# Between two blocks: who scales x and how TensorE turns it, a gate multiply on GpSimd, a four-slot weight ring and three held weight tiles

### Which function is being tuned?

```python
def rmsnorm(x, g):
    y = xf * lax.rsqrt(jnp.mean(xf * xf, axis=-1, keepdims=True) + EPS)
    return y * g
def modulate_in(x, g_pre, mod, j):
    return rmsnorm(x, g_pre) * (1.0 + mod[:, :, 3 * j + 1]) + mod[:, :, 3 * j]
def gated_residual(x, out, g_post, mod, j, weight):
    return x + weight * mod[:, :, 3 * j + 2] * rmsnorm(out, g_post)
def ffn_sublayer(x, mod, j, g_pre, g_post, w13, w2):
    a, g = jnp.split(modulate_in(x, ...) @ w13, 2, axis=-1)
    return gated_residual(x, (silu(g) * a) @ w2, g_post, mod, j, 0.5)
```

### What was edited?

The diagonal matrix is gone. VectorE writes x times 1/rms into a copy (`norm_x`), and TensorE turns it with `transpose` against the identity; the turn of the last tile is issued inside `first_units`. The second half of the output is evicted to a tile of its own (`ub`), from which ScalarE squares and GpSimd multiplies with the gate. The output weights go through four half slots instead of two, three of the last weight tiles are loaded and split during the first column half and held, and the next block's first weight splits, the evictions of the first half, the gate tile and the late modulation jobs have other places in the order. The order of the matmuls is the same.

```diff
-                    for k in range(KD):
-                        last = mm(TR[t % 2][:, k, :], X[:, t, k::KD], diag[:, t % 2, :], start=True, stop=True)
+                for k in range(KD):
+                    last = nc.tensor.transpose(TR(s, t)[:, k, :], part[:, t, k::KD], ident[:])
...
# first_units (TensorE)
+                        if s and h == 0 and r == 1:
+                            turn_x(s, NT - 1)
...
# split (ScalarE): two units further ahead
-                need(act, pe_unit, n - 1 + i * per)
+                need(act, pe_unit, (n - 3 if u >= 2 else n - 1) + i * per)
...
# boundary (ScalarE)
-                for q in range(NT + 3):
+                for q in range(NT + 2):
+                    if 1 <= q <= NT and s < len(SUBS):
+                        square_x(s, q - 1)
                     if s and q < NT:
                         square_out(s - 1, 1, q)
-                    if 1 <= q <= NT and s < len(SUBS):
-                        square_x(s, q - 1)
-                    if q >= 3 and s < len(SUBS):
-                        modulate(s, q - 3)
-                        if q == 6:
-                            split(plan[s][0]["nin"] + 1)
+                        if q == NT - 1 and s < len(SUBS):
+                            split(plan[s][0]["nin"])
+                    if q == NT and s < len(SUBS):
+                        split(plan[s][0]["nin"] + 1)
+                    if q >= 2 and s < len(SUBS):
+                        modulate(s, q - 2)
...
# GpSimd
+            def gate_second_half(s, t):
+                pool.wait_ge(out_evac, plan[s][-1]["oe"] + NT + t + 1)
+                pool.tensor_tensor(part[:, t, 512:D], ub[:], G[:, cond(t), 512:D], ALU.mult).then_inc(gated_rest, 1)
...
             for s, kind in enumerate(SUBS):
                 for q in range(NT + 1):
                     if s and q < NT:
+                        gate_second_half(s - 1, q)
                         post_r(s - 1, q)
                     if q:
                         pre_r(s, q - 1)
...
# VectorE
+            def norm_x(s, t):
+                dve.wait_ge(r_pre, NT * s + t + 1)
+                V.tensor_scalar(part[:, t, :], X[:, t, :], rms[:, 0, t:t + 1], None, ALU.mult).then_inc(xn_ok, 1)
...
             def boundary(s):
-                for q in range(NT + 4):
+                for q in range(NT + 3):
                     if s and q < NT:
+                        if q:
+                            dve.wait_ge(ssq_post, NT * (s - 1) + q)
+                            dve.wait_ge(gated_rest, NT * (s - 1) + q)
                         evac(plan[s - 1][-1], 1, q)
-                    if s and 1 <= q <= NT:
-                        gate_second_half(s - 1, q - 1)
-                        add_out(s - 1, q - 1)
-                    if q >= 4 and s < len(SUBS):
-                        split_h(s, q - 4)
-                        if q == 7:
-                            split(plan[s][0]["nin"] + 1)
+                    if q >= 3 and s < len(SUBS):
+                        split_h(s, q - 3)
+                    if 1 <= q <= NT and s < len(SUBS):
+                        norm_x(s, q - 1)
+                    if s and q == NT - 1 and s < len(SUBS):
+                        split(plan[s][0]["nin"])
+                    if s and q < NT:
+                        add_out(s - 1, q)
+                    if q == NT and s < len(SUBS):
+                        split(plan[s][0]["nin"] + 1)
...
# out_phase (VectorE)
+                    if final and u == 4:
+                        gate_tile(s)
+                    if final and 5 <= u < 5 + HELD:
+                        split_held(s, u - 5)
+                    z, r = divmod(u - 1, 3)
+                    if r < 2 and 0 <= z < late:
+                        job_half(ph, jobs + z, r)
+                    if u == K + 2:
                         for t in range(NT):
                             evac(ph, 0, t)
```

More of the change, by code:

```diff
@@ L194, in build @@
         assert conv_at + 2 * (TOK + 16) * 4 <= end
[L196 removed]
+        h_mod = at("h_mod", [P, KD, TOK], where["hT_lo"])
+        ub = at("out_half", [P, 512], where["u_tmp"])
         ada0 = at("ada_first", [P, PRO, KD, MODW], arena)
[L199 to L200 removed]
+        adab0 = at("ada_bias_first", [2, PRO * MODW], where["hT_hi"])
+        mrow0 = at("mod_row_first", [2, PRO, MODW], where["hT_hi"] + PRO * MODW * 4)
         assert arena + PRO * KD * MODW * 4 <= end
@@ L207, in build @@
         red = at("mod_parts", [P, 2, JOBS_MAX * JB], j0 + (KD + 4) * JW * 4)
-        assert j0 + (KD + 4) * JW * 4 + 2 * JOBS_MAX * JB * 4 <= end
+        held_at = j0 + (KD + 4) * JW * 4 + 2 * JOBS_MAX * JB * 4
+        held_hi = at("held_hi", [P, HELD, 512], held_at, F32R)
+        held_lo = at("held_lo", [P, HELD, 512], held_at + HELD * 2048, F32R)
+        held_raw = at("held_raw", [P, HELD, 512], held_at + HELD * 2048)
+        assert held_at + 2 * HELD * 2048 <= end
         FT = at("featT", [P, 20, TOK], arena)
+        mix = at("mix_act", [P, 2, 2, 4, TOK], arena, F32R)
         a1 = arena + 20 * TOK * 4
@@ L345, in inv, with out_units @@
             return ph["iv"][n % 2] + (n - first) // 2 + 1
+        def out_units(ph):
+            K, H = ph["k"], ph["held"]
+            low = K - min(TAIL, K) if H else K
+            return [(d, k) for d in range(2) for k in range(K) if not (d == 1 and low <= k < low + H)]
+        half_of = lambda u: slice(4 * (u // 2 % 2), 4 * (u // 2 % 2) + 4)
         OR = lambda ph, d, t: (ph["oe"] // NT + d) * (NT - 1) + t + 1
@@ L456, in load_in, with load_out @@
                         load_job(ph, -1, i)
[L458 to L469, removed]
+            def load_out(s, w, row0, ph, u0=0):
+                for u, (d, k) in enumerate(out_units(ph)):
+                    if u < u0:
+                        continue
+                    n = ph["nout"] + u
+                    jobs, late = ph.get("jobs", 0), ph.get("late", 0)
+                    z, r = divmod(u - 1, 3)
+                    if r == 0 and 0 <= z < late:
+                        load_job(ph, jobs + z)
+                    sp.wait_ge(w_lo_ok, n - 1)
+                    dma(raw[:, n % 2, 0:4, :].rearrange("p a b -> p (a b)"),
+                        w[row0 + k * P:row0 + (k + 1) * P, d * 512:(d + 1) * 512]).then_inc(w_loaded[n % 2], 16)
+                    i = u - 3
+                    if 0 <= i < ph["held"]:
+                        if i == 0:
+                            sp.wait_ge(act_ready, ph["ar"] + ph["k"])
+                            need(sp, pe_unit, ph["nin"])
+                        k = ph["k"] - min(TAIL, ph["k"]) + i
+                        dma(held_raw[:, i, :], w[row0 + k * P:row0 + (k + 1) * P, 512:D]).then_inc(held_loaded[i], 16)
             done = None
@@ L552, in _ @@
                         load_cols(s + 1)
[L553 to L557, removed]
+                        load_out(s, ab_w_out[0], 0, ph, 1)
             for t in range(NT):
@@ L600, in three, with turn_x @@
                 return mm(out, a_lo, b_hi, start=False, stop=final)
[L602 to L610, removed]
+            def turn_x(s, t):
+                pe.wait_ge(xn_ok, NT * s + t + 1)
+                if s:
+                    oe = plan[s][0]["oe"]
+                    if t == 0:
+                        pe.wait_ge(out_evac, oe - NT)
                         if plan[s - 1][-1].get("jobs"):
                             pe.wait_ge(mrow_ok, plan[s - 1][-1]["bt"] + 1)
-                    if t >= 2:
-                        pe.wait_ge(hmod_ok, NT * s + t - 1)
-                    for k in range(KD):
-                        last = mm(TR[t % 2][:, k, :], X[:, t, k::KD], diag[:, t % 2, :], start=True, stop=True)
-                    last.then_inc(xT_ok, 1)
+                    if t in (1, 3):
+                        pe.wait_ge(out_evac, oe - NT + (1 if t == 1 else NT))
+                if t >= 2:
+                    pe.wait_ge(hmod_ok, NT * s + t - 1)
+                for k in range(KD):
+                    last = nc.tensor.transpose(TR(s, t)[:, k, :], part[:, t, k::KD], ident[:])
+                last.then_inc(xT_ok, 1)
             def unit_half(p, h, width=P):
@@ L656, in in_unit @@
                 last.then_inc(pe_unit, 1)
[L658 to L686, removed]
@@ new lines, in out_phase, with weights, bank_free @@
+            def out_phase(s, ph, a_hi, a_lo):
+                K, units = ph["k"], out_units(ph)
+                final = ph["held"] > 0
+                low = K - min(TAIL, K)
+                of = {dk: u for u, dk in enumerate(units)}
+                def weights(d, k, bank, t):
+                    tok = slice(t * P, (t + 1) * P)
+                    if (d, k) in of:
+                        u = of[d, k]
+                        p = (ph["nout"] + u) % 2
+                        b_hi, b_lo = (z[:, p, half_of(u), :].rearrange("p a b -> p (a b)") for z in (w_hi, w_lo))
+                    else:
+                        b_hi, b_lo = held_hi[:, k - low, :], held_lo[:, k - low, :]
```

(127 more changed lines are left out.)

75 lines of the change are left out of this document (40 added, 35 removed).

### Where does the old version spend its time?

One profiled execution on the slowest core, in us unless ns is written; L12 is line 12 of the kernel. 1 busy time (PEld: TensorE's weight loads), 2 busy tenths in 40 slices (PEclk: granted clock), 3 DMA queues, 4 the chain that ended last, 5 costly groups with the idle time before them and its releaser, 6 DMA issues.

```text
span 2937.2 us, 41468 instructions
## 1 busy us (share of the span) xinstructions
PE 2783.7 (95%) x15844; PEld 2545.8 (87%) x15844; DVE 1508.5 (51%) x2660; ACT 677.5 (23%) x1192; POOL 185.7 (6%) x245
## 2 busy tenths in 40 slices
PE   8999999899789978899999899999989998999997
PEld 5997997799667766899899699889979988998996
DVE  2885885622155554785587478533244434323333
ACT  3211111422132111411111231111142124111112
POOL 1000000200000021200000110000030012000002
PEclk9999999999855588999999999999989999999999
DMA  6543543222611002343454334322212221222222
GB/s 204 150 129 114 159 147 119 64 73 72 97 26 21 9 3 89 100 147 108 125 151 136 101 100 144 104 83 79 85 59 72 72 92 53 79 64 82 76 86 86
DMA packets 385469, 276.05 MB, mean 94 GB/s; under 512 B 49729, under 2 KB 351041, under 8 KB 385365
## 3 DMA queue, kind: packets, MB, share of 16 engines
q1 hardware_dynamic: 385366, 274.67, 31.9%
HBM read 266.88 MB, written 7.71 MB: 93 GB/s over the span
## 4 chain that ended last, share of the span: by engine, by line
PE 83%; DVE 8%; DMA 3%; ACT 2%; POOL 2%; issue 2%; SPq 1%; DVEq 0%; POOLq 0%; ACTq 0%
PE psum L654 51%; PE psum L598 6%; PE psum L600 6%; PE psum L599 6%; PE psum L616 3%; PE psum L623 3%; DVE mod_acc L1206 2%; PE psum L769 2%; PE psum L746 2%; PE psum L758 1%; DMA w_raw<-in_ab_w_out_dram 1%; DVE w_lo L1233 1%; DMA w_raw<-in_ffn_w_dram 1%; SPq L364 1%; ACT w_hi L902 1%
## 5 line engine op out<-in xcount | busy, mean ns | idle before, releaser
L1233 DVE TENSOR_TENSOR w_lo<-w_raw,w_hi 128x1024 fp32r<-128x1024 f32 (+1 forms) x437 | 423.3, 969 | 904.2 <-ACT w_hi L902 900.1
L654 PE MATMUL psum<-hT_hi,w_hi 128*128 128x320 f32 (+1 forms) x3472 | 792.3, 309 | 3.1 <-DVE part L1277 1.6
L654 PE MATMUL psum<-hT_hi,w_lo 128*128 128x320 f32 (+1 forms) x3472 | 790.9, 309 | 0.0
L654 PE MATMUL psum<-hT_lo,w_hi 128*128 128x320 f32 (+1 forms) x3472 | 790.9, 309 | 0.0
L902 ACT ACTIVATE w_hi<-w_raw 128x1024 fp32r<-128x1024 f32 (+1 forms) x437 | 372.7, 853 | 1213.6 <-PE psum L654 535.3
L654 PEld LDWEIGHTS psum<-hT_hi,w_hi 128*128 128x128 f32 (+1 forms) x3472 | 578.8, 187 | 6.0 <-DVE part L1277 2.9
L654 PEld LDWEIGHTS psum<-hT_lo,w_hi 128*128 128x128 f32 (+1 forms) x3472 | 579.5, 187 | 0.8
L654 PEld LDWEIGHTS psum<-hT_hi,w_lo 128*128 128x128 f32 (+1 forms) x3472 | 579.1, 187 | 0.8
L598 PE MATMUL psum<-w_hi,act_hi 128*128 128x512 f32 x960 | 384.3, 400 | 18.9 <-DVE w_lo L1233 18.9
L599 PE MATMUL psum<-w_lo,act_hi 128*128 128x512 f32 x960 | 381.2, 397 | 0.0
L600 PE MATMUL psum<-w_hi,act_lo 128*128 128x512 f32 x960 | 381.0, 397 | 0.0
(11 more groups left out here) (173 smaller groups left out, 2018.7 us busy)
## 6 DMA issues: line engine op xcount, KB each, us to landing
w_raw<-in_ffn_w_dram SPq DMA_DIRECT2D x176, 512.0 KB, 4.0
ada_raw<-in_ada_w_dram SPq DMA_DIRECT2D x128, 512.0 KB, 3.6
w_raw<-in_ffn_w_dram SPq DMA_DIRECT2D x176, 256.0 KB, 2.6
w_raw<-in_ab_w_in_dram SPq DMA_DIRECT2D x28, 512.0 KB, 4.1
w_raw<-in_sc_w_in_dram SPq DMA_DIRECT2D x24, 512.0 KB, 4.0
ada_first<-in_ada_w_dram SPq DMA_DIRECT2D x8, 1024.0 KB, 12.7
gate<-modulation SPq DMA_DIRECT2D x6, 1024.0 KB, 6.3
w_raw<-in_ab_w_out_dram SPq DMA_DIRECT2D x16, 256.0 KB, 2.8
```

Of the source, the lines that this page charges most:

```text
L654: last = mm(IN[p][0:width, h, 0:HT], a, b[:, k, h * HT:(h + 1) * HT], start=(k == 0 and a is hi and b is hT_hi), stop=(k == KD - 1 and a i ...
L1233: V.tensor_tensor(d_, a, b.bitcast(F32), ALU.subtract).then_inc(w_lo_ok, 1)
```

### How fast was the old version?

| what | before |
|---|---|
| time, median of 3 runs | 2936.88 us (2936.51 to 2937.87) |
| the profiled execution: its time, its span | 2938.99 us, 2937.2 us |
| busy PE / DVE / ACT / POOL | 95% / 51% / 23% / 6% of the span |
| chain that ended last | PE 83%, DVE 8%, DMA 3%, ACT 2%, POOL 2% |
| ScalarE modulation (L935), mean of one of eight | 499 ns |
| VectorE split of h for one tile (L1263, L1264) | 0.69 and 1.23 us |
| ScalarE square with its accumulator read, half tile / whole tile | 0.82 / 1.25 us |
| last boundary: first eviction begins, last residual add ends | 2919.94 us, 2934.15 us |
| window 2426 to 2465 us: PE busy, granted clock | 30.64 of 39 us, 0.87 |

### What was expected?

TensorE was taken to bound the blocks, and the engines feeding the turns to set the pace between them. Boundaries +20, end +7, start -8 and output phases -15 summed to +4: 2941 us, between 2918 and 2957.

### Did it help?

New time over old: 1.0149, so slower.

The changed kernel takes 2980.93 us (median of 4 runs, 2979.32 to 2981.35) against 2936.7 us: a ratio of 1.0149, 95% interval 1.0131 to 1.0166. It is 44 us slower.

What follows compares the result with a forecast made beforehand.

Steps and rivals of the forecast that it cites:

- the likeliest case: The whole kernel: slower than before, chance 0.41, against faster 0.33 and within 0.2% 0.26.
- The five boundaries: Between one block's last matmuls and the next block's first units: about 4 us lost at each of five, +20.
- the output phases: Output phases: the waits for low parts, 20.2 us, mostly go, as evictions and late jobs find a ring with slack, -15.
- The start: First block: turns no longer hold the first units; five of 3.9 us against three modulations of 4 us and a split, -8.
- The end: After the last block, without a next block: a tile takes 4.4 us instead of 2.9, +7.
- The cycle of a tile: Between blocks: each tile closes a loop through eviction, squares, GpSimd steps, scaling and add, 6 us with handoffs against 3.9 before.
- The gap before the first units: Between blocks: third tile of h ready 32.2 us after the first finished bank, where before it took 30.8.
- the turn inside: Between blocks: the turn placed inside the first units adds 1.2 us.
- the clock: Between blocks: TensorE, idle for most of the gap, should restart at the lower clock, estimated at 1.5 us.
- -23 us of gains: The sum's gains: -8 at the start and -15 in the output phases.
- +27 us of losses: The sum's losses: +20 at the five boundaries and +7 at the end.

### Why was the prediction wrong?

2941 us was forecast, with a range to 2957 and 0.41 for slower; 2980.93 were measured. The direction of the likeliest case held, the size did not: +4 us against +44.

**The main cause.** The new order between blocks turns five overlapping tiles into a cycle that VectorE, ScalarE and GpSimd walk one after the other, and the gate multiply on GpSimd stands in it and holds VectorE. Evicting one tile ahead into a second tile, with ScalarE's squares reordered to match, brought the ratio from 1.0149 to 1.0074 and the gap between blocks from 29.7 to 26.3 us. With the gate put back on VectorE as well it was 1.0002 and 22.8 us. With the gate put back alone it was 1.0096 and 28.2 us. The new turn is not to blame: alone in the kernel before it gives 0.9940, 16.5 us faster, and a gap of 24.1 us where the kernel before has 27.8. Of the 39.5 us by which the profiled execution grew, the five boundaries hold 34.4 and the end 6.2.

**The steps that failed.** Two terms of the sum missed by 14.4 us each. The five boundaries were forecast at +20 and measured +34.4, and the output phases were forecast at -15 and measured -0.6. The start missed by 8.8 us more: -8 forecast, +0.8 measured. The end came out near.

**The cycle of a tile, forecast 6 us.** Right in kind and nearly in size: 5.6 us, and 6.97 where VectorE also splits a tile of h. The sum behind the 6 was not right: its own terms (0.7, 2.1, twice 0.9, 0.7 and 1.3) make 6.6 us. The trace shows what made up for it: ScalarE's square of the new x runs beside the eviction of 0.7 us. The gap before the first units was forecast 1.4 us longer than before and came out 1.9 longer (29.7 against 27.8).

**The first units, forecast +1.2 for the turn inside and +1.5 for the clock.** This is the term that was mis-sized at the boundaries. They grew from 14.3 to between 19.0 and 19.7 us. The turn is 1.05 us, as forecast. The first unit took 5.8 to 6.5 us where a half unit at the upper clock takes 3.6, so the clock costs 2.2 to 2.9 us, 12.5 us over the five boundaries. And 1.5 us are a wait that the sum put at nothing: the turn of the fifth tile stands behind the first unit, its modulation began only at 2494.13 us, and the second half waited for its split, which ended 5.0 us behind the turn with only 3.6 us of matmuls between. A boundary lost 6.5 to 7.4 us and not 4. With the turn made by a matmul, which keeps the clock up (0.98 over the first units), the first unit fell to between 3.9 and 4.8 us, 9.0 us less over the five, and the wait stayed at 1.5 us. So the clock's share is real and the wait is not a part of it. That run was slower all the same, as the longer turn inside the first units took more than it gave. No run of the new order kept the first units short: with the loss gone (1.0002) they still took 18.2 to 19.3 us, and it is the gap, 5 us shorter than in the kernel before, that pays for them.

**The output phases, forecast -15.** Measured -0.6. The step that failed is "mostly go, as evictions and late jobs find a ring with slack". TensorE's waits for low parts were 20.2 us before and are 22.7 after. The last phase of the third block did fall, from 86.1 to 81.1 us: there the evictions and the gate tile had stood together, and a wait of 3.6 us is gone with the lower clock behind it. But the late jobs moved to the head of the phase, and the first output phase of the same block, where TensorE had waited 0.2 us, rose from 78.0 to 81.1 us, with two waits for the low part:

```profile
1382.51 0.50 PE L617 MATMUL psum<-w_hi,act_hi 128*128 128x512 f32 x1 [1.22 <-DVE w_lo L1308]
1391.61 0.50 PE L617 MATMUL psum<-w_hi,act_hi 128*128 128x512 f32 x1 [1.59 <-DVE w_lo L1308]
```

They have different reasons. The chain that ended last shows, in order of time (mod_acc is a job of the modulation, w_raw the weights as loaded, w_lo the split on VectorE):

```profile
1373.93 1.99 DVE mod_acc L1281 x5
...
1376.00 0.37 SPq L380
...
1376.41 4.67 DMA w_raw<-in_ffn_w_dram
...
1381.77 0.69 DVE w_lo L1308
...
1386.12 3.26 DVE mod_acc L1281 x8
```

The load of the weights for the first wait stands in SyncE's order behind the load for the late job, and that one waits until VectorE has read the data of the job before (until 1375.92 us). So the weights land at 1381.08 us, while VectorE is idle. The second wait comes from the job itself, which VectorE works off ahead of the next split. This part is read from the two traces; no run took the late jobs back alone.

**The start, forecast -8.** Measured +0.8. The terms given, five turns of 3.9 us against three modulations of 4 us and a split, make -5.6 us with the split of 1.9 us that the trace shows, not -8. And they left out that in the first block all five turns still stand ahead of the first units on TensorE. The turns are short but their input isn't earlier: ScalarE makes the squares of x of a tile only behind the modulation of the tile two before it, and the inverse root and the scaling wait for them.

```profile
42.34 2.90 ACT L998 ACTIVATE h_mod<-psum,mod_cols 128x128 f32<-128x128 f32 x8 [4.27 <-PE psum L635]
45.10 1.10 ACT L989 ACTIVATE junk<-x 128x1024 f32<-128x1024 f32 x1
...
47.95 0.75 DVE L1341 TENSOR_SCALAR part<-x,rms 128x1024 f32<-128x1024 f32 x1 [0.72 <-POOL rms L1180]
```

The last turn ended at 59.2 us, where it had ended at 59.5. The first units then ran in a stretch at 0.92 of the clock instead of 1.00. The other kernels with the transpose in the new order had the first units of the first block done at 74.6 to 76.2 us. With the new turn alone in the old order the start did gain 2.7 us.

**The end, forecast +7.** Measured +6.2, for the reason given: 4.04 us from add to add, where it was 2.5.

**What had to be seen in the profile.** The total was small because -23 us of gains cancelled +27 us of losses. The gains were read off a group of waits (20.2 us) and off the length of the turns at the start, without asking what would be in front of the same engines in the new order. The losses had been followed step by step and had the right kind, but at the boundaries one wait was left out and the clock's price was put too low.

The Trainium skill, "SBUF — State Buffer", section "Who interferes with whom", says that VectorE in a two-port mode, or with two inputs from SBUF against a GpSimd operation that reads SBUF, shares a port pair with it that one of them holds for its whole instruction while the other waits. The traces agree. A scaling of 0.75 us begun just behind the gate multiply took 1.74, an add of 1.28 took 2.27, in both cases 1.0 us of the gate's 1.26 on top; and a 128x1 step of GpSimd took 1.17 us instead of 0.19 while VectorE split a tile.

### What carries over to other kernels?

Work taken off the busiest engine counts only where that engine is what others wait for: the turns fell by 64 us and TensorE's waits for them rose by 66 (42.4 to 108.4). When the order between engines changes, write one item's cycle from a step to the same step of the next item through all engines, and ask of each single buffer whether its next fill could stand one item earlier; here that, with the matching order on ScalarE, was half of the loss. A job that moves to the head of a phase brings its load with it: in the phase shown above the weights stood behind that load in the queue, and the deeper ring of split weights was of no use while they had not landed.

### What did the runs show of the hardware?

The transposes cost 1.05 us for eight of 128x128 fp32 at the upper clock (granted 1.00) and 1.97 at the lower (0.50); eight matmuls with the identity took 3.93 at 1.00, and up to 4.2 in the gap.

VectorE and GpSimd delay each other in both directions, here by about 1 us each time: 1.28 to 2.27 us for a residual add, 0.75 to 1.74 for a scaling, 1.23 to 2.17 for the split of a tile, 0.19 to 1.17 for a 128x1 step of GpSimd.

A gap in which TensorE is busy for 7.9 of 29.7 us ran at a mean granted clock of 0.56, and the clock stayed at 0.50 for the first 4 us of the 5.8 us unit behind it. One with 17.4 of 29.7 us ran at 0.83, but ended in 3.1 us of idle time; the clock was 1.00 there and 0.68 over the unit behind it. One whose last turn of 4.2 us stood right ahead of the first unit had 0.93 over that unit.
